# One core's query projection packed three outputs to a bank, and the key-page gathers issued in one run

### What is the reference?

```python
proj = x @ w_in
z, xbc, dt, q, k, v, gates = jnp.split(proj, IN_SPLITS, axis=-1)
xbc, conv_state = causal_dwconv(xbc, conv_prev, conv_w, conv_b)   # silu(conv), x/B/C
y, h_last = ssd_scan(xs_h, dt, a, bm, cm, h0)
attn_out = attend(q, k, v, sb_logit_bias) @ w_attn_br   # decode: k, v from a paged cache
mixed = sigmoid(g_ssm) * (gated_rms_norm(y, z) @ w_ssm_br) + sigmoid(g_attn) * attn_out
x = layer_norm(ALPHA * x + mixed @ w_out)
x = layer_norm(ALPHA * x + square(relu(x @ w_up)) @ w_down)
# gather_pages: cache[page_table], 16 pages of 128 keys for each decode sequence
```

### Which lines change?

The query units no longer rotate over banks 3, 4 and 5 with a copy each; three of them stand side by side in one bank, and ScalarE copies a bank at once (3, 3 and 2 units). TensorE doesn't wait for these copies inside the query stage. ScalarE casts K0 ahead of the last convolution's silu and not after Q5's copy. GpSimd gathers the key pages without waiting for pieces of B2 and B3, with the tail copies after pages 6 and 14.

```diff
+QB = 3
...
             for n in range(KT):
-                if n >= 3:
-                    pe.wait_ge(s_qev, n - 2)
-                own_tokens(U_Q + n, PS[:, 3 + n % 3, 0:W])
+                own_tokens(U_Q + n, PS[:, 3 + n // QB, W * (n % QB):W * (n % QB) + W])
                 if n == 3:
                     turn_b(2)
...
-            def keep_q(n):
-                act.wait_ge(s_unit, U_Q + n + 1)
-                nc.scalar.copy(qT[:, n, :], PS[:, 3 + n % 3, 0:W]).then_inc(s_qev, 1)
-
-            for n in range(KT):
-                if n == KT - 1:
-                    conv_silu(3, bown[:, 3, :])
-                keep_q(n)
-                if n in (KT - 3, KT - 1):
-                    split_w(U_K + (n == KT - 1))
+            def keep_q(b):
+
+                lo, hi = QB * b, min(QB * b + QB, KT)
+                act.wait_ge(s_unit, U_Q + hi)
+                nc.scalar.copy(qT[:, lo:hi, :], PS[:, 3 + b, 0:W * (hi - lo)].rearrange("p (n w) -> p n w", w=W)).then_inc(s_qev, 1)
+
+            keep_q(0)
+            keep_q(1)
+            split_w(U_K)
+            conv_silu(3, bown[:, 3, :])
+            keep_q(2)
+            split_w(U_K + 1)
...
             pool.wait_ge(s_unit, U_B + 2)
-            key_pages(0)
+            for n in range(3):
+                key_pages(n)
             keep_tail(1, 17)
-            for n in range(2):
-                pool.wait_ge(s_piece, n + 1)
-                key_pages(1 + n)
-            pool.wait_ge(s_unit, U_B + 3)
-            key_pages(3)
+            for n in range(3, 7):
+                key_pages(n)
             keep_tail(2, 18)
-            for n in range(2):
-                pool.wait_ge(s_piece, n + 3)
-                key_pages(4 + 2 * n)
-                key_pages(5 + 2 * n)
+            key_pages(7)
             pool.wait_ge(s_dt, 11)
             pool.dma_start(cum_scr, dtu[:, 0:OWN]).then_inc(s_cumw, 16)
             keep_tail(3, 19)
```

More of the change, by code:

```diff
@@ L264, in build @@
         s_hlo = sem("s_hlo")
-        s_unit, s_piece, s_zeros = sem("s_unit"), sem("s_piece"), sem("s_zeros")
+        s_unit, s_zeros = sem("s_unit"), sem("s_zeros")
         s_raw, s_conv, s_silu, s_tail = sem("s_raw"), sem("s_conv"), sem("s_silu"), sem("s_tail")
@@ L405, in k_step, with all_tokens @@
                               k == 0, k == KT - 1)
-            def all_tokens(u, b0, between=(), pages=False):
+            def all_tokens(u, b0, between=()):
                 pe.wait_ge(s_wl, halves(SPLIT.index(u)))
@@ L414, in all_tokens @@
                             op.then_inc(s_unit, 1)
-                        elif pages and k == KT - 1:
-                            op.then_inc(s_piece, 1)
                         for f in between:
@@ L484, in _ @@
             pe.wait_ge(s_raw, 1)
-            all_tokens(U_B + 2, 3, [lambda i: turn_b(0) if i == 2 * KT + 2 else None], pages=True)
+            all_tokens(U_B + 2, 3, [lambda i: turn_b(0) if i == 2 * KT + 2 else None])
             pe.wait_ge(s_raw, 2)
-            all_tokens(U_B + 3, 0, [lambda i: turn_b(1) if i == 2 * KT else None], pages=True)
+            all_tokens(U_B + 3, 0, [lambda i: turn_b(1) if i == 2 * KT else None])
             pe.wait_ge(s_raw, 3)
@@ L525, in key_logits @@
                 if c == 0:
-                    pe.wait_ge(s_qev, KT)
+                    pe.wait_ge(s_qev, 3)
                     pe.wait_ge(s_qbd, 4)
@@ L1239, in _ @@
             copy(dec[:, :, :].rearrange("p a b -> p (a b)"), PS[:, 6, 320:352]).then_inc(s_dec, 1)
-            dve.wait_ge(s_qev, KT)
+            dve.wait_ge(s_qev, 3)
             for c in range(2):
```

### What did one profiled run look like?

How to read it: one execution, slowest core, us unless ns; L and a number is a source line. 1 busy time by engine, 2 the same in 40 slices (tenths; PEclk the granted TensorE clock), 3 DMA queues, 4 the chain that set the end, 5 groups by cost and what they waited for, 6 DMA issues and landing times.

```text
span 688.7 us, 12735 instructions; the slowest of 8 cores (676.1 to 688.7 us)
## 1 busy us (share of the span) xinstructions
PE 663.2 (96%) x5240; PEld 633.6 (92%) x5240; DVE 359.1 (52%) x553; ACT 305.7 (44%) x532; POOL 235.5 (34%) x328
## 2 busy tenths in 40 slices
PE   6999896899999999999999999999999999999995
PEld 4899886899989999999999999999999999999995
DVE  3469542106888788888888788875102133000013
ACT  3465403115686667777666667775110023110001
POOL 0026217004136646545456646543200122220011
PEclk9999998799999999999999999999999999999998
DMA  8753925106121122222231122227999888888810
GB/s 202 239 148 95 254 94 135 44 1 210 62 77 48 50 82 81 81 75 72 81 81 47 51 81 81 81 73 219 318 362 305 292 294 264 299 293 292 296 69 32
DMA packets 36553, 102.65 MB, mean 149 GB/s; under 512 B 4976, under 2 KB 12688, under 8 KB 36496
## 3 DMA queue, kind: packets, MB, share of 16 engines
q1 hardware_dynamic: 27472, 92.37, 41.4%
q10 hardware_dynamic: 6912, 4.20, 3.0%
q0 software_dynamic: 2112, 5.27, 2.8%
HBM read 98.83 MB, written 2.99 MB: 148 GB/s over the span
## 4 chain that ended last, share of the span: by engine, by line
PE 91%; DMA 3%; DVE 2%; ACT 2%; issue 1%; SPq 0%; DVEq 0%
PE PS L731 29%; PE PS L397 14%; PE PS L398 13%; PE PS L399 12%; PE PS L436 6%; PE PS L442 5%; PE PS L651 4%; PE PS L637 2%; PE PS L620 2%; DMA work<-x 2%; DMA ring<-w 1%; PE PS L600 1%; ACT work L801 1%; PE PS L520 1%; PE PS L602 1%
## 5 line engine op out<-in xcount | busy, mean ns | idle before, releaser
L397 PE MATMUL PS<-xh,wh 128*128 128x342 f32 x576 | 192.2, 334 | 4.0 <-DVE xl L1140 1.8
L398 PE MATMUL PS<-xl,wh 128*128 128x342 f32 x576 | 185.3, 322 | 6.0 <-issue 6.0
L399 PE MATMUL PS<-xh,wl 128*128 128x342 f32 x576 | 185.2, 322 | 0.7 <-issue 0.7
L801 ACT ACTIVATE work<-work 128x1024 f32<-128x1024 f32 (+5 forms) x82 | 77.4, 946 | 128.8 <-DVE work L1360 70.9
L397 PEld LDWEIGHTS PS<-xh,wh 128*128 128x128 f32 x576 | 109.4, 190 | 17.4 <-issue 17.3
L398 PEld LDWEIGHTS PS<-xl,wh 128*128 128x128 f32 x576 | 109.6, 190 | 5.2 <-issue 5.2
L399 PEld LDWEIGHTS PS<-xh,wl 128*128 128x128 f32 x576 | 109.5, 190 | 3.3 <-issue 3.3
L1166 DVE SCALAR_TENSOR_TENSOR xs<-raw,convp_sb,xs 128x1028 f32<-128x1028 f32 x60 | 82.7, 1379 | 2.1
L436 PE MATMUL PS<-xo,ring 128*128 128x129 f32 (+1 forms) x448 | 53.9, 276 | 1.5 <-ACT qT L889 1.5
L1519 DVE SCALAR_TENSOR_TENSOR work<-work,PS 128x129 f32<-128x129 f32 x8 | 2.3, 290 | 101.0 <-PE PS L731 101.0
L436 PEld LDWEIGHTS PS<-xo,ring 128*128 128x128 f32 x448 | 51.9, 191 | 2.1 <-ACT qT L889 1.7
(11 more groups left out here) (233 smaller groups left out, 1147.5 us busy)
## 6 DMA issues: line engine op xcount, KB each, us to landing
ring<-w SPq DMA_DIRECT2D x90, 512.0 KB, 4.9
late<-w SPq DMA_DIRECT2D x72, 512.0 KB, 5.0
work<-x SPq DMA_DIRECT2D x4, 513.0 KB, 10.4
big<-x SPq DMA_DIRECT2D x4, 513.0 KB, 12.7
big<-cum_scr ACTq DMA_DIRECT2D x16, 128.0 KB, 4.2
ring<-w SPq DMA_DIRECT2D x4, 256.0 KB, 7.0
kT_v<-h ACTq DMA_DIRECT2D x16, 64.0 KB, 3.9
hl<-hlast POOLq DMA_DIRECT2D x16, 64.0 KB, 5.0
```

The lines of the kernel that those rows point to most:

```text
L397: mm(out, w_hi, hi, start=start, stop=False)
L398: mm(out, w_hi, lo, start=False, stop=False)
L399: return mm(out, w_lo, hi, start=False, stop=stop)
L801: return nc.scalar.activation(out, in_, f, **kw)
```

### How fast was the old version?

| | |
|---|---|
| median of three runs | 690.35 us |
| the profiled execution: its time, its span | 690.89 us, 688.7 us |
| spans of cores 0 to 4 | 676.1, 676.7, 678.0, 677.8, 677.8 us |
| spans of cores 5 to 7 | 688.7, 681.4, 687.6 us |
| mean granted TensorE clock, core 0 and core 5 | 0.995, 0.985 |
| busy on core 5: TensorE, VectorE, ScalarE, GpSimd | 663.2, 359.1, 305.7, 235.5 us |
| TensorE's share of the chain that ended last | 91% |
| query matmuls (line 436, all own-column units, x448) | 53.9 us, 276 ns mean |

### Faster or slower?

The kernel now needs 1.0% more time.

The changed kernel takes 697.21 us (median of five runs, 696.72 to 706.55) against 690.32 us for the kernel before, a ratio of 1.0101 with a 95% interval of 1.0077 to 1.0125. It is slower by 6.9 us. In two of the five runs (698.2 and 706.55 us) one half of the chip ran at a lower clock than usual, and the ratio leaves them out.

The account below looks back on a forecast made before the run. TensorE was taken as nearly always busy, so only its own waits count: 1.5 us before Q3 plus 0.7 to 0.9 before K0, about 2.3 us, gives 688.0 us, with a range of 679.0 to 690.6.

Parts of the forecast that it names:

- out some 7 to 10 us sooner: The sixteen key gathers, issued in one run at 1.2 us each, finish that much earlier, off the queue time of K0's load.
- strongest rival: Denser key gathers bring the unexplained stops into B2 and B3, some 8 us less 2.3 gained: 696 us; slower had chance 0.14.
- move along with the rest: TensorE's unexplained stops under the value page gathers on core 5 (6.0 us at one line) were expected to shift, not vanish.
- lower bound of 679 us: Were the stops under the value gathers to vanish, the time would be near 679 us.
- waits before the fourth query unit (Q3) and before K0: Query stage: the 1.49 us wait before Q3 goes, and 0.7 to 0.9 us before K0; about 2.3 us in sum.
- the gain is kept behind K0: After K0 TensorE is bound by its own work, so the gain of about 2.3 us lasts.
- the early gathers speed up K0's load: Earlier key gathers leave K0's weight load queue time, so it should gain more than the 1.5 us from Q3's earlier end.
- the stops under the value gathers stay: On core 5, TensorE's 6.88 us of work in 15 us during value page gathers, at clock 0.69, was expected to remain.

### Why was the prediction wrong?

The prediction was 688.0 us with 679.0 to 690.6; measured were 697.21 us.

**The main cause.** The changed kernel issues its key gathers, GpSimd's indirect DMAs of 128 rows each, in one unbroken run of 14 or 16, and on four of the eight cores such a run stops TensorE. On core 5, the slowest, the run of 14 lasts from 41.1 to 59.2 us and TensorE's stops from 52.8 to 61.8 us. The two weight units B2 and B3, which TensorE works on in this time, take 8.6 us longer, and the core's span goes from 688.7 to 694.6 us. With the change to the gathers alone these units took 32.8 us on core 5, and with the change to the queries alone 23.9 us, as in the kernel before; the kernels took 716.97 and 706.42 us on one chip (712.15 and 704.99 at the lowest). With the same gathers cut into runs of eight, the keys' and the values', TensorE filled both places again (74 matmuls from 54 to 65 us where the change to the gathers alone had 23), and the kernel took 700.0 us, where the kernel before took 711.42 on that chip (698.42 and 705.95 at the lowest).

**The step that failed.** The prediction took gathers issued in one run for a pure gain, "out some 7 to 10 us sooner", and its sum had no term for TensorE's time beside them; it measured 8.6 us on core 5. It had these stops as its strongest rival, at 696 us, with a chance of 0.14 for any slower time, and the rival came in. The evidence was in the trace of before: it had gathers in runs of 2, 6, 8 and 16, and TensorE was held up only under the run of 16, on four cores (by 12.7, 12.4, 4.5 and 0.9 us on cores 5, 7, 6 and 4, against the 50.7 us that the key and value units K0, K1, V0 and V1 took on the others). That the stops begin late in a run was to be read there too: on core 5 the value gathers began at 101.2 us and the stops at 112.5, on core 7 at 99.6 and 110.6. The prediction called the stops unexplained and let them "move along with the rest", where the change made a second run of nearly that length.

That the rival's 696 us lies 1 us from the measured time is in part luck. It took the present stops at 8 us, which is the idle time alone (8.1 us on core 5); with the half clock and the matmuls that stand alone they cost 12.7 us. The new run was of 14 gathers and not of 16, and cost 8.6. The prediction's lower bound of 679 us, for a kernel in which the stops vanish, lies 9 us under its forecast, so it too took them for less than they cost.

**What the query part is worth.** The prediction put TensorE's waits before the fourth query unit (Q3) and before K0 at 1.5 and 0.7 to 0.9 us, 2.3 in all. On the four cores without stops the time from the first query matmul to the first key page fell by 2.6, 1.8, 1.7 and 1.3 us, 1.9 in the mean, and on the four with stops by 1.3 to 3.0. So this term nearly held. That the gain is kept behind K0 held too: the K and V units took 50.7 us before and after on those four cores. Their spans fell by 3.5 us, of which 1.3 us lie in the last stage and 0.4 us ahead of B2, and these were not traced further. The term reached the metric only as a discount: core 5 got 1.3 us of it, as a transposition of B after its fourth query unit waited 1.1 us for ScalarE's convolution rows.

**That the early gathers speed up K0's load.** This held on the cores without stops. There the last key gather was issued 9 to 11 us sooner, and K0's cast began 1.4 to 2.7 us earlier, counted from the first query matmul (on core 0 at 77.7 us for 80.0). On core 5 the last gather went out at 73.3 us, 1.3 us later than before. With the gathers put back late and the query part alone changed, the wait before K0 was 1.2 to 2.5 us on the eight cores, and the kernel was no faster than before (693.34 against 691.47 us, ratio 1.0022). So the two parts were not additive: on that chip the query part was worth nothing without the early gathers.

**That the stops under the value gathers stay.** On core 5 they did: K and V took 62.6 us after 63.3. On cores 4 and 6 they did not stay as they were: core 4 went from 51.6 to 55.3 us, and core 6 from 55.2 to 50.7, most of the 5.8 us that it gained. No run here shows why. Only in the kernel that cuts the value gathers into two runs of eight did they go on all cores, but for 0.42 us on two.

**What is not the cause.** Bytes: with half the bytes in each key gather TensorE did 22 matmuls from 54 to 65 us, as few as with all. Weight traffic: on core 5 of the changed kernel a stretch in the middle of the stops, 55 to 60 us, had no weight packets at all (packets, MB, share of the 16 DMA engines):

```profile
q0 software_dynamic: 203, 0.57, 43.9%
```

This is the only queue of that window. It also bears on instruction supply. The Trainium skill, "Runtime: NRT & Kernel Launch", section "Instruction fetch mechanics", says that an engine's sequencer fetches its instructions in blocks of 16 KiB over a DMA queue of its own, while it executes the block before. The trace agrees in the size (the page of the profile has 42 packets of 0.69 MB on queue 8, that is 16 KB each), and has none of them in that window. The next one came at 63.5 us, when TensorE had been running again for 1.7 us, so it was not what TensorE had waited for.

What in a long run of gathers holds TensorE up is open: no run here shows the mechanism, nor why it takes about 11 us to begin or hits some cores hard (5 and 7, on another chip 1 and 3) and others not at all. Two more things are not separated. All stops of all runs fall on the three-pass matmuls, and the runs of eight that lasted 12 us without a stop (61.0 to 73.0 us in the kernel before) reached past them into the query stage; so whether the number of gathers or the time counts, and whether other matmuls would be stopped, is not shown.

### What carries over to other kernels?

Idle time that a profile puts down to nothing is a cost like any other: find what runs beside it, on which cores and how long after what start, before moving more of the same work to a new place. Count GpSimd's indirect gathers by the run and not in total; here runs of eight with pauses of 2.7 to 6.1 us cost at most 0.8 us on any core, and sixteen in a row cost 12.7 us on the slowest. Price such a stretch by what the whole stage lost against a core without it, and not by the idle time alone. And with a metric of the slowest core, look at what the change does to that core: five of the eight got faster, and the time got worse.

### What did the runs show of the hardware?

- TensorE's stops begin 11 to 14 us after the first gather of a long run on the hardest hit cores, mostly 11 (41.1 and 52.8, 107.9 and 119.3 us on core 5 of the changed kernel, 101.2 and 112.5 in the kernel before), and end 2 to 4 us after the last. On lightly hit cores they begin later (102.0 and 121.9 us on core 6 of the kernel before). From 54 to 65 us core 5 did 23 matmuls, one in 0.48 us, where 74 are usual, one in 0.15 us.
- The granted clock falls to half within the stops and stays so for 6.8 to 13.7 us on the hardest hit cores; on core 5 of the changed kernel it was half from 58.7 to 65.6 and from 123.6 to 133.8 us. In the second run with the query part alone changed it fell for 3.4 us on five of the eight cores, after waits of 1.8 to 2.5 us before K0; on the other three the wait was 1.2 to 2.0 us and it stayed full.
- GpSimd issues an indirect gather of 128 rows every 1.2 us, whether rows are of 1 KB or 512 bytes, with single ones of up to 2.2 us, and needs 0.53 to 0.55 us for a plain DMA of 128 rows of 1 KB. The Trainium skill, "DMA: Bandwidth & Descriptors", section "SWDGE vs HWDGE vs iDMA", says that DMAs issued from GpSimd, direct and indirect, have their descriptors computed by software there. The traces agree in the queue: with either kind for the keys the one software queue moved the same 5.27 MB in 2112 packets in all. They differ in GpSimd's time by a factor of more than two.
